# Seven projection slabs in three fp32r passes, one bias product, and scores ahead of transposes

## The diff under test

Seven slabs (the second of lru_x, two of lru_gate, two of q, kv, qi) go from fp32 to three fp32r passes, with the normalised activations split once into h2_high and h2_low and the weight areas alternating between two places. The mean squares move ahead of qi, and lru_ri behind it. The eight bias products, each on a broadcast row, become one product of 8 rows ahead of the experts, whose rows go to DRAM and are spread there to 128 copies. In the sliding-window heads the scores of pair m + 2 come ahead of the transposes of pair m, the output products come one pair later, and the turned probabilities get four buffers where there were two.

```diff
@@ -234,15 +237,15 @@
     p.add("experts", one + one, times=NE // 2 - 1)
     p.add("experts_last", one + cells + cells + "W" + "WW" + cells + "AA")
     p.add("norm2", "WWWW")
-    p.add("lru_x", "WWWW", [1, 3])
-    p.add("lru_gate", "WWWW", [1, 3])
-    p.add("q", "WWWW", [1, 3])
+    p.add("lru_x", "WW", [1])
+    p.add("lru_x1", "WW", [1], split=1)
+    p.add("lru_gate", "WWWW", [1, 3], split=2)
+    p.add("q", "WWWW", [1, 3], split=2)
+    p.add("kv", "WW", [1], split=1)
+    p.add("qk_ms", "W" * 5)
+    p.add("qi", "WW", [1], split=1)
     p.add("lru_ri", "W" * 8, [7])
-    p.add("kv", "WW", [1])
-    p.add("qi", "WW", [1])
     p.add("kiwi", "WW")
-    p.add("bias", "W" * 8)
-    p.add("qk_ms", "W" * 5)
     p.add("gate_a", "WWWW", [1, 3])
...
-            p.add("swa_heads", "A" + "WWAW" * 6 + "WWW" * 2)
+            p.add("swa_heads", "A" + "AWW" + "AWWW" * 5 + "WWW" * 2 + "W")
...
@@ -459,6 +462,10 @@
     def split_areas(name, s):
 
         t_ = {n: twins[n][:, :] for n in ("AB", "A3", "A4", "A5", "A6", "A8")}
+        if name in ("lru_x1", "lru_gate", "q", "kv", "qi"):
+            if (plan.split0[name] + s - plan.split0["lru_x1"]) % 2 == 0:
+                return [(0, twins["AC"][:, 2048:4096]), (2048, t_["A4"])]
+            return [(0, t_["A3"]), (2048, twins["xn"][:, :, :].rearrange("p t d -> p (t d)"))]
...
+        b = open_bank("bias_row", 0)
+        batch(mm(b[0:8, :], rel_in[:, :], const("buckets")[0:32, :], start=True, stop=True))
...
+        def h2_parts(k, at=0, n=T):
+            return h2_high[:, k, at:at + n], h2_low[:, k, at:at + n]
+
+        def h2_fresh(k):
 
             if k % 2 == 0:
-                pe.wait_ge(S["h_scaled"], k // 2 + 1)
+                pe.wait_ge(S["h2_split"], k // 2 + 1)
+            return h2_parts(k)
 
         feature_major("lru_x", 0, 0, h_raw, DC, ready=h_ready, behind=lambda f: rstd_row(2) if f == 0 else None)
-        feature_major("lru_x", 2, 1, hT, DC, ready=h_scaled)
+        feature_major3("lru_x1", 0, 0, h2_fresh, src=h2_parts)
         for s in range(2):
-            feature_major("lru_gate", 2 * s, s, hT, DC)
+            feature_major3("lru_gate", 2 * s, s, h2_parts)
         for s in range(2):
-            feature_major("q", 2 * s, s, hT, DC)
+            feature_major3("q", 2 * s, s, h2_parts)
+        feature_major3("kv", 0, 0, h2_parts, n_f=2)
+        w = split_slab("kv", 0)
+        b = open_bank("kv", 1)
+        for t in range(TT):
+            for k in range(DC):
+                last = mm3(b[:, t * T:(t + 1) * T], h2_parts(k, t * P, P), w(512 * k + 256, 256), k == 0, k == DC - 1)
+        batch(last)
+        all_copied("q", range(4))
+        copied(pe, "kv", 0)
+        for i in range(5):
+            b = open_bank("qk_ms", i)
+            src = sq2[:, 2 * i:2 * i + 2, :].rearrange("p c t -> p (c t)") if i < 4 else sqk[:, :]
+            batch(mm(b[:, :], ones_mean[:, :], src, start=True, stop=True))
+        feature_major3("qi", 0, 0, h2_parts)
...
-        pe.wait_ge(S["rel_ready"], 1)
-        for h in range(8):
-            b = open_bank("bias", h)
-            batch(mm(b[:, :], rel_rep[:, h, :], const("buckets")[0:32, :], start=True, stop=True))
...
+        def swa_out(m):
+
+            b = open_bank("swa_heads", swa_at(m, "out"))
+            for d in range(2):
+                copied(pe, "swa_heads", swa_at(m, "turned", d))
+            for late in range(2):
+                for d in range(2):
+                    last = mm(b[64 * d:64 * d + 64, P * late:T], v4[:, late, (m // 4) * 64:(m // 4 + 1) * 64],
+                              pT3[2 * (m % 2) + d][:, T * late:T + P * late], start=(late == 0), stop=(late == 1),
+                              tile_position=(0, 64 * d), skip_group_check=True)
+            batch(last)
+
         swa_scores(0)
         copied(pe, "swa_q", Q_AT[3])
         rope("swa_rope3", 0, pairs(q3, 3))
         swa_scores(1)
         for m in range(8):
-            g = m // 4
+            if m < 6:
+                swa_scores(m + 2)
             pe.wait_ge(S["p3_ready"], 16 + m + 1)
             for d in range(2):
                 b = open_bank("swa_heads", swa_at(m, "turned", d))
                 batch(causal_blocks(b, lambda t: p3[2 * (m % 2) + t][:, d, :]))
-            if m < 6:
-                swa_scores(m + 2)
-            b = open_bank("swa_heads", swa_at(m, "out"))
-            for d in range(2):
-                copied(pe, "swa_heads", swa_at(m, "turned", d))
-            for late in range(2):
-                for d in range(2):
-                    last = mm(b[64 * d:64 * d + 64, P * late:T], v4[:, late, g * 64:(g + 1) * 64],
-                              pT3[d][:, T * late:T + P * late], start=(late == 0), stop=(late == 1),
-                              tile_position=(0, 64 * d), skip_group_check=True)
-            batch(last)
+            if m:
+                swa_out(m - 1)
+        swa_out(7)
...
         for i in range(4):
+            two_ = slice(2 * i, 2 * i + 2)
+            act.wait_ge(S["h_scaled"], i + 1)
+            run(h2_high[:, two_, :], hT[:, two_, :], ACT.Copy).then_inc(S["h2_high"], 1)
+        high("lru_x1", 0)
+        filled(act, "lru_x", 1)
+        high("lru_gate", 0)
+        for i in range(2):
+            copy_out("lru_x1", i, l_t[:, 4 + 2 * i:6 + 2 * i, :].rearrange("p g t -> p (g t)"))
+        for i in range(4):
+            if i % 2 == 0:
+                high(*(("lru_gate", 1), ("q", 0))[i // 2])
             copy = l_g[:, 2 * i:2 * i + 2, :].rearrange("p g t -> p (g t)")
             filled(act, "lru_gate", i)
             frees(run(copy, work_bank("lru_gate", i)[:, :], ACT.Gelu_apprx_tanh), "lru_gate", i)
         for i in range(4):
+            if i % 2 == 0:
+                high(*(("q", 1), ("kv", 0))[i // 2])
             filled(act, "q", i)
             run(q2[:, 2 * i:2 * i + 2, :].rearrange("p g t -> p (g t)"), work_bank("q", i)[:, :], ACT.Copy)
             frees(run(sq2[:, 2 * i:2 * i + 2, :].rearrange("p g t -> p (g t)"), work_bank("q", i)[:, :],
                       ACT.Square), "q", i)
-        for i in range(8):
+        high("qi", 0)
...
+        for i in range(2):
+            rsq(2 * i)
+            if i == 0:
+                rsq(1)
+            copy_out("qi", i, qi[:, 2 * i:2 * i + 2, :].rearrange("p g t -> p (g t)"))
+        ri(0)
+        rsq(3)
+        for i in range(1, 5):
+            ri(i)
+        rsq(4)
+        for i in range(5, 8):
+            ri(i)
...
+        def swa_high(m):
+
+            filled(act, "swa_heads", swa_at(m, "out"))
+            run(o_high[:, m, :], work_bank("swa_heads", swa_at(m, "out"))[:, 0:T], ACT.Copy).then_inc(S["o_high"], 1)
+
         for m in range(2):
             swa_exps(m)
         for m in range(8):
             for d in range(2):
-                copy_out("swa_heads", swa_at(m, "turned", d), pT3[d][:, :], n=384)
-            filled(act, "swa_heads", swa_at(m, "out"))
-            run(o_high[:, m, :], work_bank("swa_heads", swa_at(m, "out"))[:, 0:T], ACT.Copy).then_inc(S["o_high"], 1)
+                copy_out("swa_heads", swa_at(m, "turned", d), pT3[2 * (m % 2) + d][:, :], n=384)
+            if m:
+                swa_high(m - 1)
             if m < 6:
                 swa_exps(m + 2)
-            if m >= 6:
-                high("swa_out", m - 6)
+            if m == 6:
+                high("swa_out", 0)
+        swa_high(7)
+        high("swa_out", 1)
...
+        copied(pool, "bias_row", 0)
+        pool.dma_start(skew_row.rearrange("(h j) -> h j", h=8), bias_row).then_inc(S["rows_out"], 16)
         rsqrt(2)
-
-        for h in range(8):
-            copied(pool, "bias", h)
-        pool.dma_start(skew.rearrange("(p n) -> p n", p=P), bias_row[:, :, :].rearrange("p h j -> p (h j)"))\
+        filled(pool, "lru_x", 1)
+        pool.wait_ge(S["rows_out"], 16)
+        pool.dma_start(skew.rearrange("(p n) -> p n", p=P), wide(skew_row.rearrange("(p n) -> p n", p=1), 0, P))\
             .then_inc(S["rows_out"], 16)
-        pool.wait_ge(S["rows_out"], 16)
+        pool.wait_ge(S["rows_out"], 32)
+        filled(pool, "qi", 1)
...
+        for i in range(4):
+            two = slice(2 * i, 2 * i + 2)
+            dve.wait_ge(S["h2_high"], i + 1)
+            v.tensor_tensor(h2_low[:, two, :], hT[:, two, :], h2_high[:, two, :].bitcast(fp32), ALU.subtract)\
+                .then_inc(S["h2_split"], 1)
+        low("lru_x1", 0)
...
+        low("lru_gate", 0)
+        for i in range(2):
             copied(dve, "lru_x", i)
+            copied(dve, "lru_x1", i)
         for c in range(DC):
             ins = v.tensor_scalar(l_ua[:, c, :], l_t[:, c, :], col("lru_conv_w_2", 3 * DC + c),
                                   col("lru_conv_b_2", c), ALU.mult, ALU.add)
         for s in (1, 2, 3):
             link(ins)
+            if s < 3:
+                low(*(("lru_gate", 1), ("q", 0))[s - 1])
             for c in range(DC):
```

(74 more changed lines are left out.)

## What the kernel has to compute

```python
def second_block(x, p, mix_norm, w_in, ...):
    xn = _rmsnorm(x, mix_norm[l])
    lru_x, lru_gate, q, k, v, qi, ki, wi, gate_a, gate_b = _split_cols(xn @ w_in[l])
    ua = _causal_dwconv(lru_x, lru_conv_w[l], lru_conv_b[l])
    ya = _rg_lru(ua, ...)                       # gates from two block-diagonal products, then a scan
    ya = (ya * jax.nn.gelu(lru_gate)) @ w_lru_br[l]
    qh = _rmsnorm(q.reshape(b, s, N_HEADS, HEAD_DIM), q_norm[l])
    kh = _rmsnorm(k.reshape(b, s, N_KV_HEADS, HEAD_DIM), k_norm[l])
    # indexer: qi, ki, wi choose the keys; logits get bias = rel_bias[_t5_bucket(distance)]
    yb = _dsa_attention(qh, kh, vh, qih, ki, wih, rel_bias) @ w_attn_br[l]
    merged = jax.nn.sigmoid(gate_a) * ya + jax.nn.sigmoid(gate_b) * yb
    x = x + merged @ w_out[l]
    ...

def banded_attention(q, k, v, window, sinks):   # 16 heads of 64, window of 128
    s = jnp.where(mask, q @ k * dh ** -0.5, NEG)
    m = jnp.maximum(jnp.max(s, axis=-1, keepdims=True), sinks)
    e = jnp.exp(s - m)
    return (e / (jnp.sum(e, axis=-1, keepdims=True) + jnp.exp(sinks - m))) @ v
```

## Baseline

| | before |
|---|---|
| time, median of 3 runs | 2850.24 us (2850.13 to 2851.53) |
| the profiled execution: its own time, its span | 2853.13 us, 2851.3 us |
| TensorE matmul, VectorE, ScalarE busy | 88%, 43%, 26% of the span |
| mean of one ScalarE copy of half a slab (L1692, into AB or A) | 1883 ns, 1821 ns |
| mean of one VectorE subtraction of half a slab (L2119, AB or A) | 2260 ns, 2182 ns |
| median time of a slab from issue to landing (w_in of this program) | 7.3 us |

### One profiled run, no edit

The page is one execution under the profiler, slowest core; times in us unless marked ns, Lnnn a source line. Parts: engine busy times, 40 slices in busy tenths (PEclk is TensorE's granted clock), DMA queues, the critical chain, the costliest instruction groups (busy, mean ns, idle before and its releaser), DMA issues.

```text
span 2851.3 us, 34982 instructions
## 1 busy us (share of the span) xinstructions
PE 2500.2 (88%) x14315; PEld 1731.4 (61%) x14316; DVE 1234.4 (43%) x1831; ACT 747.7 (26%) x1086; POOL 21.6 (1%) x38
## 2 busy tenths in 40 slices
PE   6999876766777677789999999999989999996998
PEld 4997221211222121268687998888958888884887
DVE  2365100000000000033444776876586777765676
ACT  3332000000000000013222334434264343435333
POOL 1000000000000000000000000000000000000000
PEclk8999867777767777799899999999989999997999
DMA  8668999999999999964434555555404555540553
GB/s 315 226 243 309 409 416 417 419 418 419 417 416 419 418 419 417 416 223 141 148 118 148 177 192 172 177 181 178 154 10 163 191 192 178 180 174 30 175 179 118
DMA packets 272101, 720.69 MB, mean 253 GB/s; under 512 B 11217, under 2 KB 128993, under 8 KB 238849
## 3 DMA queue, kind: packets, MB, share of 16 engines
q1 hardware_dynamic: 270000, 708.88, 65.8%
q0 software_dynamic: 2000, 10.38, 1.0%
HBM read 716.08 MB, written 3.15 MB: 252 GB/s over the span
## 4 chain that ended last, share of the span: by engine, by line
PE 57%; DMA 23%; SPq 8%; issue 8%; DVE 4%; ACT 2%; POOL 0%; DVEq 0%; POOLq 0%; ACTq 0%
PE bank L1353 9%; SPq L736 7%; PE bank L945 7%; DMA ring<-in_w_gate_e 5%; DMA xn<-in_w_up_e 5%; PE bank L878 5%; PE bank L880 5%; PE bank L879 5%; DMA A<-in_w_gate_e 4%; PE bank L1354 4%; PE bank_pair L878 4%; PE bank_pair L879 4%; PE bank_pair L880 4%; DMA ring<-in_w_up_e 3%; DMA AB<-in_w_up_e 2%
## 5 line engine op out<-in xcount | busy, mean ns | idle before, releaser
L1354 PE MATMUL bank<-HT_r,ring_r 128*128 128x256 f32 x1408 | 395.4, 281 | 0.0
L1354 PEld LDWEIGHTS bank<-HT_r,ring_r 128*128 128x128 f32 x1408 | 266.4, 189 | 0.7
L2378 DVE TENSOR_TENSOR A<-bank,A 128x512 f32<-128x512 f32 x16 | 11.1, 692 | 586.8 <-PE bank L1152 586.8
L880 PE MATMUL bank<-HT_r,ring_r 128*128 128x256 f32 x904 | 255.7, 283 | 0.0
L1353 PE MATMUL bank<-HT_r,AB_r 128*128 128x512 f32 x640 | 228.8, 401 | 1.4 <-DVE HT_r L2127 1.4
L1353 PE MATMUL bank<-HT_r,AC_r 128*128 128x512 f32 x640 | 226.5, 398 | 0.0
L2119 DVE TENSOR_TENSOR ring_r<-ring,AB_r 128x2048 fp32r<-128x2048 f32 (+1 forms) x80 | 177.5, 2260 | 101.2 <-ACT AB_r L1692 101.2
L1152 PE MATMUL bank<-ring,A 128*32 128x512 f32 x768 | 144.2, 840 | 82.9 <-DMA ring<-in_w_gate_e 47.1
L2119 DVE TENSOR_TENSOR ring_r<-ring,A_r 128x2048 fp32r<-128x2048 f32 (+1 forms) x82 | 175.8, 2182 | 16.1 <-ACT A_r L1692 16.1
L880 PE MATMUL bank_pair<-A_r 128*128 128x512 f32 x456 | 178.9, 392 | 0.0
L1692 ACT ACTIVATE AB_r<-ring 128x2048 fp32r<-128x2048 f32 (+1 forms) x80 | 146.8, 1883 | 106.6 <-DMA ring<-in_w_up 36.5
(11 more groups left out here) (479 smaller groups left out, 4452.8 us busy)
## 6 DMA issues: line engine op xcount, KB each, us to landing
ring<-in_ffn_w_gu SPq DMA_DIRECT2D x88, 1024.0 KB, 6.8
ring<-in_w_up_e SPq DMA_DIRECT2D x48, 1024.0 KB, 26.5
ring<-in_w_gate_e SPq DMA_DIRECT2D x48, 1024.0 KB, 22.7
ring<-in_w_down_e SPq DMA_DIRECT2D x48, 1024.0 KB, 19.5
ring<-in_w_in SPq DMA_DIRECT2D x46, 1024.0 KB, 7.3
ring<-in_ffn_w_down SPq DMA_DIRECT2D x40, 1024.0 KB, 6.8
A<-in_w_gate_e SPq DMA_DIRECT2D x32, 1024.0 KB, 19.0
A<-in_w_up_e SPq DMA_DIRECT2D x32, 1024.0 KB, 26.6
```

The lines of the kernel that those rows point to most:

```text
L880: return mm(out_, lhs[1], rhs[0], start=False, stop=stop, skip_group_check=True)
L1354: last = mm(both[:, 1, :], low, h_high[:, k, :], start=False, stop=(k == DC - 1), skip_group_check=True)
```

## A guess before measuring

TensorE was taken to bound the second block's projections, and a circle of TensorE, VectorE and ScalarE the sliding-window heads; 2850 - 26 (projections) - 9 (heads) = 2815 us, range 2804 to 2830.

## On the chip

New time over old: 0.9883, so faster.

| | before | after |
|---|---|---|
| time, median of four runs (lowest to highest) | 2850.46 us (2850.13 to 2851.53) | 2817.55 us (2816.26 to 2818.57) |
| ratio of the times, 95% interval | | 0.9883 (0.9867 to 0.9898) |
| span of the profiled execution | 2851.3 us | 2816.7 us |

The account below looks back on a forecast made before the run.

Parts of the forecast that it names:

- Three passes instead of fp32: Second block's projections: a slab costs 11.5 us in three passes against 13.9 in fp32; seven slabs save 17 us.
- the strongest objection: Splitting may not run ahead; each slab waits 6.1 us, seven lose 43 us, time 2858 us; slower given 0.02.
- The bias products: Second block's projections: eight products, 13.3 us on the chain, go; the one replacing them among DMA-bound experts costs nothing.
- What comes back in the projections: Gate products behind the indexer's queries wait about 5 us on VectorE's mean squares; the 8.3 us before gate_a shrink about 1.
- the 26: Net saving in us forecast for the second block's projections, after what comes back.
- The scan: Second block's projections: the scan ends near the end of gate_a, just in time.
- The heads: Sliding-window heads: scores and mask hide behind VectorE's weighting; rounds fall from 6.88 to about 5.4 us, six give 9 us.
- Two small readings: Scores in the heads end 6.88 us apart; splitting a slab, two copies and the last subtraction, takes 6.1 us.

## Review

### Why the prediction was right, and where its steps were not

The forecast was 2815 us, made of 26 us less in the second block's projections and 9 us less in the sliding-window heads. Measured were 2817.55 us, 33 us less than before. Both parts gain, but by the traces the projections gave 19.5 us and the heads 14.9. Two errors of about 6 us went opposite ways; that the total came within 3 us is luck.

**What made the kernel faster.** Three parts, each taken back alone: with the seven slabs in fp32 again the kernel took 2834.88 us, 17 us more; with the heads in their old order 2833.97 us, 16 us more; with eight products of the bias shape put back 2830.12 us, 13 us more. The 46 us of these three exceed the 33 us gained. By the trace the new order of stages brings costs of its own that these three do not hold: a wait of 5.3 us and 5.6 us of slow clock, told below.

**Three passes instead of fp32: right.** The forecast priced a slab at 11.5 us in place of 13.9 and the seven at 17 us. Six slabs ran at 11.5 us each, without one wait of TensorE for a load, a copy or a subtraction. So the strongest objection, that splitting could not run ahead of TensorE and would cost 43 us, did not come about. The Trainium skill, "FP8 and Floating Point Precision", section "TensorE Precision Notes", says that true fp32 takes four passes through the array, high and low halves in all four combinations. The trace comes near it and does not show the passes themselves: a fp32 product of 256 columns leaves two records and takes 0.44 us (27.86 us for 64), 3.6 times the 0.12 us of one fp32r pass.

**The bias products: right.** Priced at the 13.3 us that they held on the chain, they cost 12.6 us when products of their shape were put back. They had run at a granted clock of 0.52. The stage in which the single product now stands did not grow (1.7 us shorter).

**What comes back in the projections: the wait right in size, its cause wrong for the greater part, and the slow clock left out.** The mean squares were to shrink by 1 us, from 8.3, and took 7.2 us. The forecast put 5 us on the wait of the recurrence's gate products (lru_ri), taking as its cause that VectorE frees a bank only every 5.4 to 5.5 us. The wait was 5.3 us. But with qi's slab in fp32, 2.4 us longer at full clock, it was 5.3 us all the same, and with the last two square roots moved ahead of the first sigmoid on ScalarE it fell to 2.2. So ScalarE's program order made 3.1 us of it, and VectorE's pace the other 2.2. The fourth square root stood behind a sigmoid that needs the first gate product, and so could not start before the end of qi:

```profile
1335.29 0.60 ACT L1667 ACTIVATE A<-bank 128x512 f32<-128x512 f32 x1 [3.93 <-PE bank L889]
1335.90 1.28 ACT L1853 ACT_TABLE_LOAD   x1
1337.20 0.84 ACT L1853 ACTIVATE AC<-bank,cols 128x256 f32<-128x256 f32 x2
1338.06 1.28 ACT L1848 ACT_TABLE_LOAD   x1
1339.35 0.63 ACT L1848 ACTIVATE tmp<-tmp 128x512 f32<-128x512 f32 x1
```

In this timeline of ScalarE (start, us, engine, line, operation), copy, load, sigmoid, load and root follow one another, and only then can VectorE free the bank. The Trainium skill, "ScalarE: Activation LUTs", section "What ACT_TABLE_LOAD costs", gives about 1283 ns for a load and a drain of about 1380 ns besides at every switch. The load agrees with the trace's 1.28 us. The drain does not show in it, as the next instruction starts within 0.02 us of a load's end and a load within 0.02 us of the end of the instruction before it.

What the forecast left out is TensorE's clock. Behind the two waits (2.9 us in front of qi, 5.3 us in the gate products), and at the start of gate_a, the granted clock was 0.57, 0.50 and 0.50 of 2.4 GHz, which is at or near the lower level of 1.2 GHz. That lengthened qi by 1.6 us, the gate products by 2.5 (8.64 us for 28 records of 0.22) and gate_a by 1.5: 5.6 us, nearly all of the 6.5 us missing from the 26. With the products of the small kiwi slab put into the wait, and the square roots moved too, gate_a ran at full clock and the kernel took 2811.76 us; with the roots moved alone gate_a did so as well, but the kernel took 2817.35 us, which shows no gain. The Trainium skill, "TensorE: Matmul & The Clock Gate", section "What's actually happening", says that a gate sets the clock by how busy the engine has recently been. The first two of the three slow stretches, behind waits of 2.9 and 5.3 us, agree with it. Before the third TensorE had been busy with kiwi's products of 8 columns. With the roots moved alone gate_a came behind the same products at a granted clock of 1.00, so what lowered the clock there stays open. Nor was every wait followed by a slow stretch: in the kernel of before gate_a came behind a wait of 1.65 us at 1.00.

**The scan: right.** It was said to end near the end of gate_a, just in time. It ended at 1382.8 us of the span, 6.6 us ahead of gate_a. Where gate_a ended earlier, in the kernel with kiwi put into the wait, TensorE waited 2.28 us for gate_a's sigmoid, which had waited for the scan.

**The heads: right in mechanism, mis-sized.** The forecast took scores and masks off the circle of TensorE, VectorE and ScalarE and put the remaining round at 5.4 us instead of 6.9. In the last round, at half clock, it is 5.30 us. But the four rounds before the last two take 3.96 us, at a granted clock of 1.00, where before's rounds had 0.75. The rounds of the old order put back had 0.50 and were no longer for it, 6.96 us against 6.88. In a round of before TensorE waited 2.4 us for the weighting, in one of after 1.0 us. So of 2.9 us saved a round about 1.6 is the order and 1.3 the clock. The forecast had the first alone: in the rows of before TensorE's pieces on the circle ran near half clock (0.56 from 2598.84 to 2601.01). That the shorter waits are what raised the clock fits these rounds, and no run here isolates it.

Two small readings were off, and neither moves the forecast. The scores of two rounds end 6.85 us apart (6.88 us is between their starts), and two copies and a subtraction are 6.0 us by their means, not 6.1.

### What to carry to other kernels

Before a root, an exponential or a copy is put between others on ScalarE, look up what each needs from TensorE: a function that stands behind one that waits for a later product ties two stages together, and here the wait kept its 5.3 us when the stage ahead grew. Price TensorE's share of a circle at both clock levels, since a circle with shorter pauses may run at the other level, which here gave 1.3 us a round beside the 1.6 us of the order. And when TensorE must wait for another engine's chain, put independent products there: kiwi's 9.9 us in the wait, with the roots moved, took 5.8 us off the time, up to the next bound, the scan, where the roots alone took off nothing that the times show.

### What the runs showed of the hardware that was not expected

Eight products of 32 x 128 by 32 x 512, put back in front of gate_a, kept TensorE busy without a pause for 13.9 us at a granted clock of 0.50 throughout. In six of the seven kernels timed, the work behind kiwi's gapless products of 8 columns began slow, whether it was bias products, gate_a or the gate products, and with the roots moved alone it did not. A busy row of TensorE is no proof of full clock; the granted clock of the stretch has to be read beside it.
